# Expert stage of a two-layer trunk: who copies a block's result out of PSUM, and who copies its index columns

**Trace summary.** The page is one execution under the profiler, slowest core; times in us unless marked ns, Lnnn a source line. Parts: engine busy times, 40 slices in busy tenths (PEclk is TensorE's granted clock), DMA queues, the critical chain, the costliest instruction groups (busy, mean ns, idle before and its releaser), DMA issues. The chain is left out here.

```text
span 1606.8 us, 23687 instructions
## 1 busy us (share of the span) xinstructions
PE 1452.9 (90%) x7714; PEld 1175.3 (73%) x7714; DVE 1019.9 (63%) x1448; ACT 878.0 (55%) x1397; POOL 621.4 (39%) x501
## 2 busy tenths in 40 slices
PE   7999999999499999999399999999984999999960
PEld 6888887887268877777287888878863887777850
DVE  1226341361789999998462443425448999999957
ACT  6533454332278877777364344533333877777742
POOL 5536365363022232222274544626511332222313
PEclk9999999999799999999699999999997999999985
DMA  6323243231589999997642233513345999999937
GB/s 215 86 57 95 83 134 103 57 96 50 199 305 366 374 379 363 362 367 267 246 118 70 70 105 88 151 55 78 110 148 178 363 359 358 364 373 379 371 125 303
DMA packets 140051, 336.38 MB, mean 209 GB/s; under 512 B 28209, under 2 KB 61265, under 8 KB 131793
## 3 DMA queue, kind: packets, MB, share of 16 engines
q1 hardware_dynamic: 119248, 295.61, 53.1%
q0 software_dynamic: 19008, 33.60, 5.6%
q10 hardware_dynamic: 1728, 6.29, 1.0%
HBM read 324.93 MB, written 46.14 MB: 231 GB/s over the span
## 5 line engine op out<-in xcount | busy, mean ns | idle before, releaser
L390 POOL TENSOR_TENSOR w_lo<-w_raw,w_hi 128x512 fp32r<-128x512 f32 (+3 forms) x288 | 362.3, 1276 | 353.1 <-ACT w_hi L630 352.8
L1565 DVE TENSOR_TENSOR gu_lo<-R_gu,gu_hi 128x1024 fp32r<-128x1024 f32 x256 | 299.2, 1218 | 23.2 <-ACT gu_hi L1503 23.0
L1503 ACT ACTIVATE gu_hi<-R_gu 128x1024 fp32r<-128x1024 f32 x256 | 254.2, 1054 | 89.9 <-DMA R_gu<-in_w_up_dram 54.5
L630 ACT ACTIVATE w_hi<-w_raw 128x512 fp32r<-128x512 f32 (+3 forms) x288 | 154.9, 558 | 188.4 <-PE bank L611 161.0
L1634 PE MATMUL bank<-gu_hi,xT_hi 128*128 128x512 f32 x512 | 206.2, 403 | 12.6 <-DVE xT_lo L1571 12.6
L1436 POOL DMA_INDIRECT XB<-h_rows,idx_in x68 | 100.3, 1475 | 286.7 <-PE bank L1624 261.7
L1636 PE MATMUL bank<-gu_hi,xT_lo 128*128 128x512 f32 x512 | 200.3, 391 | 0.0
L1635 PE MATMUL bank<-gu_lo,xT_hi 128*128 128x512 f32 x512 | 199.7, 390 | 0.0
L611 PE MATMUL bank<-w_hi,hT_hi 128*128 128x512 f32 (+2 forms) x512 | 179.3, 350 | 2.1 <-DVE hT_lo L786 1.0
L611 PE MATMUL bank<-w_lo,hT_hi 128*128 128x512 f32 (+2 forms) x512 | 172.9, 338 | 0.0
L611 PE MATMUL bank<-w_hi,hT_lo 128*128 128x512 f32 (+2 forms) x512 | 172.8, 337 | 0.0
(11 more groups left out here) (244 smaller groups left out, 2708.1 us busy)
## 6 DMA issues: line engine op xcount, KB each, us to landing
R_gu<-in_w_gate_dram SPq DMA_DIRECT2D x128, 512.0 KB, 6.3
R_gu<-in_w_up_dram SPq DMA_DIRECT2D x128, 512.0 KB, 15.0
R_dn<-in_w_down_dram SPq DMA_DIRECT2D x64, 1024.0 KB, 14.5
w_raw<-in_w_in_dram SPq DMA_DIRECT2D x96, 256.0 KB, 2.7
w_raw<-in_w_out_dram SPq DMA_DIRECT2D x64, 256.0 KB, 2.6
w_raw<-in_w_in_dram SPq DMA_DIRECT2D x64, 192.0 KB, 2.6
YT<-y_rows SPq DMA_DIRECT2D x20, 512.0 KB, 10.6
YT<-y_rows ACTq DMA_DIRECT2D x12, 512.0 KB, 10.1
```

What stands on the lines that cost most here:

```text
L390: g.tensor_tensor(w_lo[:, n % SPLIT, 0:ncols], raw, hi.bitcast(F32), ALU.subtract).then_inc(w_lo_ready, 1)
L630: a(w_hi[:, n % SPLIT, 0:ncols], w_raw[:, n % RAW, 0:ncols], ACT.Copy).then_inc(w_hi_ready, 1)
L1503: a(hi, raw, ACT.Copy).then_inc(unit_hi[u], 1)
L1565: v.tensor_tensor(lo, raw, hi.bitcast(F32), ALU.subtract).then_inc(unit_lo[u], 1)
```

**Timings so far.**

| | before |
|---|---|
| time, median of 3 (lowest, highest) | 1613.09 us (1611.33, 1613.88) |
| the profiled execution's own time, its span | 1608.67 us, 1606.8 us |
| busy share of the span: PE, DVE, ACT, POOL | 90%, 63%, 55%, 39% |
| mean granted TensorE clock | 0.961 |
| index copies on DVE, mean of one (500 to 680 us) | 145 ns (idx_out), 142 ns (idx_in) |
| result copy of 128x512, mean of one (500 to 680 us) | 679 ns on DVE, 598 ns on ACT |
| mean DMA rate from 480 to 740 us | 369 GB/s |

**Task.**

```python
xb = x_pad[slot_tok].reshape(NB, MOE_BLOCK, D)      # 128 token rows per block, one expert per block

def expert_block(args):
    xblk, e = args
    h = jax.nn.silu(xblk @ w_gate[e]) * (xblk @ w_up[e])   # 1024 -> 256
    return h @ w_down[e]                                   # 256 -> 1024

yb = lax.map(expert_block, (xb, block_exp)).reshape(P, D)
y = jax.ops.segment_sum(yb * slot_w[:, None], slot_tok, num_segments=T + 1)
```

**Modification.** ScalarE copies both halves of the block's result, one after the other, and signals each; DVE copies neither half. The index columns are copied by GpSimd itself just before the gather or the scatter that reads them, and DVE copies none.

```diff
-                        def ahead(s, nth, nth_in_slot):
-
+                        def set_index(index, at, done, nth):
+
+                            g.tensor_copy(index[:], at).then_inc(done, 1)
+                            pool.wait_ge(done, nth)
+
+                        def ahead(s, nth, nth_in_slot, column):
+
+                            pool.wait_ge(rows_in[s], 16 * nth_in_slot)
+                            set_index(idx_in[s], slot_tok[:, column], in_set[s], nth_in_slot + 1)
                             pool.wait_ge(x_tr, nth)
-                            pool.wait_ge(in_set[s], nth_in_slot + 1)
                             pool.sem_inc(pool_turn, 1)
                             gather(s)
...
                             if second_ahead:
-                                ahead(s, b + 3, i + 2)
-                            pool.wait_ge(out_set[s], i + 1)
-                            pool.wait_ge(y_act, b + 2)
-                            pool.wait_ge(y_dve, b + 2)
+                                ahead(s, b + 3, i + 2, bass.ds(b + 4, 1))
+                            set_index(idx_out[s], slot_row[:, bass.ds(b, 1)], out_set[s], i + 1)
+                            pool.wait_ge(y_left, b + 2)
+                            pool.wait_ge(y_right, b + 2)
...
                             act.wait_ge(yb_free[s], i + 1)
-                            a(YB[s][:, 0:BANK], bk_y[0][:], ACT.Copy).then_inc(y_act, 1)
+                            a(YB[s][:, 0:BANK], bk_y[0][:], ACT.Copy).then_inc(y_left, 1)
+                            a(YB[s][:, BANK:], bk_y[1][:], ACT.Copy).then_inc(y_right, 1)
...
-                            dve.wait_ge(yb_free[s], i + 1)
-                            v.tensor_copy(idx_out[s][:], slot_row[:, bass.ds(b, 1)]).then_inc(out_set[s], 1)
                             if second_ahead:
-                                next_rows(s, i + 2, bass.ds(b + 4, 1))
...
-                            dve.wait_ge(unit_used[UNITS - 1], b + 2)
-                            v.tensor_copy(YB[s][:, BANK:], bk_y[1][:]).then_inc(y_dve, 1)
```

More of the change, by code:

```diff
@@ L1382, in experts @@
                 hbT_hi_ready, hbT_lo_ready = sem("hbT_hi_ready"), sem("hbT_lo_ready")
-                y_act, y_dve = sem("y_act"), sem("y_dve")
+                y_left, y_right = sem("y_left"), sem("y_right")
                 pool_turn, table_set, warmed = sem("pool_turn"), sem("table_set"), sem("warmed")
@@ L1447, in _ @@
                         for s in range(2):
-                            pool.wait_ge(in_set[s], 1)
+                            set_index(idx_in[s], slot_tok[:, s:s + 1], in_set[s], 1)
                             gather(s)
                         for s in range(2):
-                            ahead(s, s + 1, 1)
+                            ahead(s, s + 1, 1, slice(s + 2, s + 3))
                         def body(i, s, next_ahead, second_ahead, first=False):
@@ L1549, in _ @@
                         v = nc.vector
-                        for s in range(2):
-                            v.tensor_copy(idx_in[s][:], slot_tok[:, s:s + 1]).then_inc(in_set[s], 1)
                         dve.sem_inc(table_set, 1)
                         dve.sem_inc(hb_ready, 1)
-                        dve.sem_inc(y_act, 1)
-                        dve.sem_inc(y_dve, 1)
+                        dve.sem_inc(y_left, 1)
+                        dve.sem_inc(y_right, 1)
                         for u in range(UNITS):
@@ L1577, in hidden @@
                             v.tensor_tensor(HB[:], bk_gu[s][:, DX:2 * DX], SG[:], ALU.mult).then_inc(hb_ready, 1)
-                        def next_rows(s, nth_in_slot, column):
-                            dve.wait_ge(rows_in[s], 16 * nth_in_slot)
-                            v.tensor_copy(idx_in[s][:], slot_tok[:, column]).then_inc(in_set[s], 1)
                         for u in range(GU_UNITS):
@@ L1585, in _ @@
                         xT_low(1)
-                        next_rows(0, 1, slice(2, 3))
-                        next_rows(1, 1, slice(3, 4))
                         for u in range(GU_UNITS):
@@ L1658, in body @@
                             pe.wait_ge(hbT_lo_ready, b + 1)
-                            pe.wait_ge(y_act, b + 1)
-                            pe.wait_ge(y_dve, b + 1)
+                            pe.wait_ge(y_left, b + 1)
+                            pe.wait_ge(y_right, b + 1)
                             for m in range(DM):
```

**Forecast.** The prediction took ACT's hand-over to DVE to bound fast blocks and weights the slower ones. Fast blocks +7 us, stage ends about +0.5 us, less 2 us from loads less late: +6 us, 1619 us, range 1608 to 1628.

**Effect.** Slower: a run takes 0.65% more time than it did.

The changed kernel took 1622.21 us (median of 4 runs, 1618.98 to 1623.11), beside 1612.21 us for the kernel before (4 runs, 1608.98 to 1613.88). The ratio is 1.0065, with a 95% interval of 1.0051 to 1.0078. So it is slower by about 10 us, inside the range given and above its middle. The profiled execution took 1618.98 us, with a span of 1617.2 us; the clock is 0.961 as before.

A forecast was written before the change was run, and what follows sets the result against it.

The forecast's parts named there:

- Vector work leaves a path that it does not set: Expert-stage blocks: DVE loses 0.68 us and two index copies of about 0.15 us, nearly 1 us, yet follows ACT's chain.
- The hand-over: Fast blocks: ACT's second copy delays DVE's low parts about 0.55 us; 9.6 us becomes about 10.0 us, +7 us over 17 blocks.
- A block of the slower stretch absorbs the copy: Blocks around 600 to 640 us: ACT's over 1 us of waiting for weights takes the copy; nothing gained.
- Some 2 us come back: After the lengthened fast blocks and stage ends: loads run less late, returning an estimated 2 us.
- GpSimd's own copies fall into its waits: Index copies moved to GpSimd: they fall into its waits, with no time added to the sum.
- The rival: Fast blocks: DVE's occupancy sets the pace, so each shortens by 0.4 us, about 1606 us; chance of faster 0.15.

**Why the prediction was right in its number and missed about half of its cause.**

The measured outcome is +10 us, and its main cause is the start of the scatter. ScalarE writes the high part of each weight tile and VectorE makes the low part from it; besides, each copies a half of a block's result, and GpSimd scatters the block's rows when both halves are there. With the change the right half is ready sooner, the scatter starts 1.95 us after the start of the left half's copy instead of 2.59 us, and the later blocks of each stage, in which ScalarE waits for weights, take longer. With one more wait that held the scatter back to 4.23 us, and every copy left where the change had put it, the kernel took 1610.0 us against 1611.74 us for the kernel before: the whole loss was gone. The opposite test agrees: with the copy of the right half left out, so that the scatter began after 1.41 us and no engine paid for a copy, the kernel still took 1618.4 us, and 1606.61 us with the scatter held back. The second cause is the one that was predicted, ScalarE's second copy ahead of the high parts that VectorE waits for. It sets the pace of the early blocks. In size the two parts are close: over two pairs of kernels that differ in who copies the right half, the early 24 blocks of both stages grew by 3.9 us and the later 34 by 4.2 us.

- *Vector work leaves a path that it does not set.* Said: VectorE loses nearly 1 us a block and nothing is gained, since it follows ScalarE. Right. VectorE's busy time fell from 39.08 to 35.81 us in 40, and it waited 0.5 us for ScalarE's first down high part in all 26 blocks from 480 to 740 us, which it had done in 5 before.
- *The hand-over costs 0.4 us in each block of the faster stretch, +7 us in all.* Right in mechanism, too large. The second copy delays VectorE's first down low part by 0.49 us (2.34 us after the left copy's start instead of 1.85 us), but a pair of blocks grew only from some 19.42 us to 19.74 to 19.80 us, less than 0.2 us a block: the block of a pair that had taken 10.04 us grew to between 10.3 and 10.5 us, and the one of 9.4 us hardly grew. Over the first 24 blocks of both stages that made +3.3 us; with the scatter held back it was +2.4 us.
- *A block of the slower stretch absorbs the copy, since the weights set its period.* This is the step that failed. It took the pace of these blocks as given by the weights, whatever else the change moved. The later 34 blocks grew by 5.6 us in the changed kernel (4.2 us over the two pairs), though ScalarE was waiting for weights in them. With the scatter held back and the same copies on ScalarE they took 336.95 us, against 347.42 us with the change as it was and 341.79 us before it. So their pace was no fixed supply rate: it moved with the time of the scatter.
- *Some 2 us come back because loads run less late.* Did not show: the waits for weights from 480 to 740 us fell only from 24.5 to 22.2 us, with 0.5 us more work on ScalarE in each of 26 blocks.
- *GpSimd's own copies fall into its waits.* Right: that part alone took 1611.14 us beside 1610.84 us. But GpSimd's timing was looked at only for what it might cost GpSimd, not for what an earlier scatter does to the blocks that wait for weights.
- *The rival, a faster kernel at 1606 us because VectorE's occupancy sets the pace.* Not what happened, but not empty: with the right half copied behind the down high parts, off the hand-over and with a scatter at 4.17 us, the kernel took 1607.73 us, ratio 0.9981.

So +6 us was forecast and +10 us measured, and the nearness is partly chance: a hand-over sized at about twice its worth stood in for a scatter that was not considered.

What stays open. The held wait moved the scatter further than the change had moved it (4.23 us, where before it was 2.59 us), so it shows that a later start is enough to remove the loss, and does not split 10 us exactly between 0.64 us of scatter and the hand-over; no run put the scatter back to 2.59 us. The held kernel is still 2.4 us slower than the kernel before in the early blocks and is 4.8 us faster in the later ones, so part of what the wait gives is a gain beyond the loss. Nor was the scatter of the kernel before held back, so how much that kernel would gain by the same wait is not shown. Two runs bear on it. With the hand-over where it was before, VectorE relieved and the scatter at 4.17 us, 3.1 us were gained (1607.73 against 1610.84 us), while the held wait gained 12 us on the changed kernel. And with the scatter moved from 2.59 to 1.41 us and no copy in its place, 7.6 us were lost, though that kernel scatters zeros in the right half and may route other rows in the second layer. Nor is it shown why an earlier scatter slows these blocks. Gathers took 8.9 to 9.0 us to land in the three kernels whose scatter starts by 1.95 us, and 8.3 to 8.5 us in the other five, which suggests that the DMA engines served something else meanwhile, but not what. The Trainium skill, "DMA: Bandwidth & Descriptors", section "🔬 Queues, rings and completion order", says that each DMA engine takes turns between the queue rows that have work for it, a packet at a time. The profile agrees so far that gathers and scatters run in a queue of their own (14.4% of the 16 engines' time from 480 to 740 us in the kernel before) beside the weights' (83.7%); the order of turns is not in any run here.

**What to carry to other kernels.**

A copy that moves to another engine also moves whatever its semaphore releases; when that is a DMA, ask where its transfer falls among the others before counting engine time. A stretch that "waits for weights" at a nearly full DMA share need not be at the limit of supply: here it went from 362 to 371 GB/s by one added wait. And when an experiment confirms a theory by moving two things at once, run the one that moves only the second, and run it on the kernel before too. Here the kernel with the right half copied later looked like full proof of the hand-over; the held scatter showed that it is only a part, worth 3.4 us with the scatter held back (1610.0 us with the second copy, 1606.61 us without it).

**What the runs showed of the hardware.**

- The later blocks of a stage, which wait for weights, took 347.42 us for 34 of them with the scatter of another queue at 1.95 us after the left copy's start, and 336.95 us with it about 2.3 us later in a 10 us block; the DMA rate from 580 to 740 us went from 362 to 371 GB/s. The DMA time share stood at 0.97 and 0.99, nearly full in both.
- A gather of 128 rows landed a median of 8.9 to 9.0 us after its issue in the three kernels whose scatter started by 1.95 us, and 8.3 to 8.5 us after it in the five whose scatter started at 2.59 us or later.
- A kernel almost without weight waits may run steadily at a better pace than one that starts faster and falls into them: the held kernel with both ACT copies, with 1.5 us of such waits from 480 to 740 us, took 336.95 us for the later 34 blocks, and its median landing of a 1024 KB load was 10.8 us; the held kernel without the right half waited 19.1 us, took 341.02 us and landed such a load in 13.2 us, though it was 5.8 us ahead by then. This was seen in one profiled execution of each and is not explained.
- A copy of a 128x1 index column is 0.14 us on DVE. On GpSimd the copy before a scatter is about 0.25 us, and the one behind it 0.69 us in the kernel after but 0.28 us where DVE keeps the right half or the scatter is held back; the part of the change that put these copies on GpSimd left the time where it was.
